# Wide modulation slices, w_out by rows for one-block parts, and another order of scores and sample norm, in a two-layer trunk step with PEER

**Trace summary.** How to read it: one execution, slowest core, us unless ns; L and a number is a source line. 1 busy time by engine, 2 the same in 40 slices (tenths; PEclk the granted TensorE clock), 3 DMA queues, 4 the chain that set the end, 5 groups by cost and what they waited for, 6 DMA issues and landing times.

```text
span 4276.8 us, 39635 instructions
## 1 busy us (share of the span) xinstructions
PE 2210.7 (52%) x11309; PEld 1055.4 (25%) x11309; DVE 2684.9 (63%) x6848; ACT 1078.3 (25%) x3593; POOL 2434.5 (57%) x2564
## 2 busy tenths in 40 slices
PE   6667657667853332334653488636933333333333
PEld 4544344435420000002440134404500000000000
DVE  3545865887566766766456755566567666766663
ACT  1231323322332221222123222222322222222221
POOL 0034534545567776776257655464577776777775
PEclk9778778678875565556776699768965655555556
DMA  9577999898999999999899999999999999999998
GB/s 296 183 283 275 351 341 351 297 362 325 394 364 409 409 409 404 409 408 403 290 398 404 409 362 359 349 406 393 364 390 409 409 409 399 403 403 400 409 406 319
DMA packets 576516, 1578.52 MB, mean 369 GB/s; under 512 B 49843, under 2 KB 237187, under 8 KB 576168
## 3 DMA queue, kind: packets, MB, share of 16 engines
q0 software_dynamic: 368640, 1342.34, 80.6%
q1 hardware_dynamic: 183570, 212.74, 14.6%
q10 hardware_dynamic: 24086, 20.92, 1.4%
HBM read 1549.63 MB, written 26.18 MB: 368 GB/s over the span
## 4 chain that ended last, share of the span: by engine, by line
DMA 31%; PE 26%; DVE 14%; POOL 12%; issue 11%; ACT 3%; SPq 2%; POOLq 0%; ACTq 0%; DVEq 0%
DMA v_ring<-in_peer_v_dram,idx_v 18%; PE ps_box L1063 10%; PE ps_v L977 8%; POOL v_ring L892 7%; DMA u_ring<-in_peer_u_dram,idx 6%; DVE u_ring L1770 4%; POOL u_ring L882 4%; DMA w_slots<-in_peer_keys_dram 3%; PE ps_box L1216 2%; DVE HT L2025 2%; DMA w_slots<-in_w_out_odd_dram 1%; SPq L455 1%; DMA w_slots<-in_w_in_odd_dram 1%; SPq L457 1%; PE ps_box L1013 1%
## 5 line engine op out<-in xcount | busy, mean ns | idle before, releaser
L1770 DVE CUSTOM_DVE_ANT_0 u_ring<-u_ring,h_cur 128x1024 f32<-128x1024 f32 x1280 | 1533.2, 1217 | 692.2 <-DMA u_ring<-in_peer_u_dram,idx 675.1
L882 POOL DMA_INDIRECT u_ring<-in_peer_u_dram,idx x1280 | 1214.4, 949 | 1069.5 <-DVE act_v L1770 535.4
L977 PE MATMUL ps_v<-v_ring,w_diag 128*32 128x512 f32 x5088 | 1002.9, 930 | 1561.8 <-DMA v_ring<-in_peer_v_dram,idx_v 1407.9
L892 POOL DMA_INDIRECT v_ring<-in_peer_v_dram,idx_v x1264 | 1204.9, 953 | 748.1 <-PE ps_v L977 383.5
L977 PEld LDWEIGHTS ps_v<-v_ring,w_diag 128*32 128x32 f32 x5088 | 188.6, 146 | 2298.5 <-issue 1676.1
L1063 PE MATMUL ps_box<-HT,w_slots 128*128 128x128 f32 (+2 forms) x1728 | 477.9, 440 | 51.5 <-ACT AR L1624 21.0
L1348 ACT ACTIVATE w_v<-w_tok 32x4 f32<-32x4 f32 x1280 | 265.5, 207 | 805.2 <-DVE w_tok L1828 773.7
L1063 PEld LDWEIGHTS ps_box<-HT,w_slots 128*128 128x128 f32 x1728 | 295.3, 216 | 238.8 <-issue 138.4
L1358 ACT ACTIVATE idx_v<-idx 32x4 uint32<-32x4 uint32 x1280 | 265.5, 207 | 238.3 <-PE ps_v L977 223.4
L1364 ACT ACT_TABLE_LOAD x79 | 101.4, 1283 | 310.6 <-DVE act_v L1770 297.9
L1779 DVE TENSOR_TENSOR w_diag<-w_v,eye 128x128 f32<-128x128 f32 x320 | 92.2, 288 | 131.3 <-ACT w_v L1348 115.2
(11 more groups left out here) (195 smaller groups left out, 2226.9 us busy)
## 6 DMA issues: line engine op xcount, KB each, us to landing
w_slots<-in_peer_wq_dram SPq DMA_DIRECT2D x48, 1024.0 KB
w_slots<-in_w_mod_dram SPq DMA_DIRECT2D x34, 1024.0 KB
u_ring<-in_peer_u_dram,idx POOLq DMA_INDIRECT x1280, 12.4
v_ring<-in_peer_v_dram,idx_v POOLq DMA_INDIRECT x1272, 12.4
w_slots<-in_w_in_odd_dram SPq DMA_DIRECT2D x16, 1024.0 KB
w_slots<-in_w_out_odd_dram SPq DMA_DIRECT2D x12, 1024.0 KB
v_ring<-in_w_mod_dram SPq DMA_DIRECT2D x11, 1024.0 KB, 12.0
s_buf<-sc ACTq DMA_DIRECT2D x78, 128.0 KB, 5.9
```

Source lines behind the costliest of these rows:

```text
L882: pool.indirect_dma_start(out=u_ring[:, k % NU, :], out_offset=None, in_=u_rows, in_offset=bass.IndirectOffsetOnAxis(ap=idx[:, h % 2, k:k ...
L892: pool.indirect_dma_start(out=v_ring[:, k % NV, :], out_offset=None, in_=v_rows, in_offset=bass.IndirectOffsetOnAxis(ap=idx_v[:, h % 2, k: ...
L977: last = nc.tensor.matmul(ps_v[QUARTER * q:QUARTER * q + QUARTER, 512 * half:512 * half + 512], w_diag[:, c % GROUPS, q, :], ring[:, (r - ...
L1770: nc.vector.tensor_tensor_reduce(u_ring[:, k % NU, :], u_ring[:, k % NU, :], h_cur[:, :], 1.0, 0.0, ALU.mult, ALU.add, act_v[:, h % 2, k:k ...
```

**Timings so far.**

| | us |
|---|---|
| time before, median of 3 runs (4268.29 to 4273.79) | 4270.0 |
| time of the profiled execution | 4278.58 |
| its span | 4276.8 |
| VectorE busy | 2684.9 (63%) |
| GpSimd busy | 2434.5 (57%) |
| TensorE busy | 2210.7 (52%) |

**Computes.**

```python
def modulation(l, cond):                       # w_mod: (2, 1024, 6 * 1024)
    m = jax.nn.silu(cond) @ w_mod[l] + b_mod[l]
    return m.reshape(cond.shape[0], 1, N_MOD, D_MODEL)

for l in range(DEPTH):
    mc = modulation(l, c_ctx[None, :]); ms = modulation(l, c)
    hc = rms_norm(xc, norm_mix_g[l]) * (1 + mc[:, :, 1]) + mc[:, :, 0]      # hs likewise
    # layer 0: concat(silu(layer_norm(conv(a))), attention) @ w_out; samples read the context keys too
    # layer 1: concat(2-D Fourier, short gated convolution) @ w_out
    xc = xc + mc[:, :, 2] * oc
    hc = rms_norm(xc, norm_ffn_g[l]) * (1 + mc[:, :, 4]) + mc[:, :, 3]
    xc = xc + mc[:, :, 5] * peer(hc, peer_wq[l], peer_keys[l], peer_u[l], peer_v[l])

# peer, for a block of 128 tokens, 8 heads:
q = (xb @ wq).reshape(n, 8, 2, 128);  s = einsum('nhpd,hpkd->nhpk', q, keys)
# 16 best of each half, 16 best of their 256 sums -> eidx, gate (8 heads x 16 rows for each token)
act = gelu(einsum('nhkd,nd->nhk', u_tab[eidx], xb))
out = einsum('nhk,nhkd->nd', gate * act, v_tab[eidx])
```

**Modification.**

- A w_mod slice is 256 rows by 1,024 columns instead of 1,024 rows by 256 columns. It takes 8 products of 256 columns, in four groups of output partitions instead of two, and four slices add up to one modulation vector in one bank; VectorE adds the bias once for each vector (layer 0).
- In parts of one block (all but the last three sample blocks) w_out comes by 256 rows and all 1,024 columns, each slice 4 products of 512 columns added up in one box. In layer 0 the slices of the attention's rows go first, one behind the mean product and one behind the variance product of the convolution's norm; the convolution's rows follow.
- The context's first scores: ScalarE handles four slices before the first softmax instead of two, three slices move behind the first 16 rows, and the sample's first norm comes without rows between its blocks. SyncE loads the sample's x and its modulation rows earlier and starts the sample's w_in before the last score stores.

```diff
+OUT_ORDER = (2, 3, 0, 1)
...
+        def wide_view(slot):
+
+            return slot_view(slot).rearrange("p c n -> p (c n)").rearrange("p (c n) -> p c n", c=2)
+
+        def mod_src(l, s):
+
+            return T["w_mod"][l].rearrange("(a c p) n -> a p c n", a=4, p=P)[s % 4][:, :, s // 4 * D:s // 4 * D + D]
...
+            if key[0] == "wmod":
+                sp.dma_start(wide_view(slot), mod_src(key[1], key[2])).then_inc(w_landed[slot], 16)
+            elif key[0] == "wout" and key[3] == 0:
+                sp.dma_start(wide_view(slot), src.rearrange("(a c p) n -> a p c n", a=4, p=P)[key[4]]).then_inc(w_landed[slot], 16)
+            else:
+                sp.dma_start(slot_view(slot), src.rearrange("(c p) n -> p c n", p=P)[:, :, col:col + WC]).then_inc(w_landed[slot], 16)
...
+                    if s == 4 and (l, g) == (0, CTX):
+                        bc_in(0, SMP)
+                        x_in(0, SMP, 0, 1)
...
+            x_in(0, SMP, 1, 4)
...
-            mix_in(0, SMP)
+            even_in(SMP)
             prep_end(0, CTX, 0)
             later_in(0)
-            even_in(SMP)
             later_weights(0)
...
-            def mod_product(out, l, s):
-
-                w = weight(pe, ("wmod", l, s))
+            def mod_product(out, l, s, start, stop):
+
+                weight(pe, ("wmod", l, s))
+                w = wide_view(weights[("wmod", l, s)][0])
                 ct = cond_t.rearrange("p (g c) -> p c g", g=2)
-                for c in range(DC):
-                    for j in range(2):
-                        last = nc.tensor.matmul(out[32 * j:32 * j + 2, :], ct[:, c, :], w[:, c, j * P:(j + 1) * P],
-                                                start=(c == 0), stop=(c == DC - 1))
+                for c in range(2):
+                    for j in range(4):
+                        last = nc.tensor.matmul(out[32 * j:32 * j + 2, :], ct[:, 2 * (s % 4) + c, :], w[:, c, j * MC:(j + 1) * MC],
+                                                start=(start and c == 0), stop=(stop and c == 1))
                 return last
...
                     rows(rate(0, g, "conv_norm", q) // 2)
+                    if q == 0:
+                        out_part(0, g, 1 if ready else 0)
...
+            def out_part(l, g, n):
+
+                s = OUT_ORDER[n]
+                weight(pe, ("wout", l, g, 0, s))
+                w = wide_view(weights[("wout", l, g, 0, s)][0])
+                if n == 0:
+                    if l == 0:
+                        given(pe, ("oT", g, 0))
+                    else:
+                        given(pe, ("gb", g, 3))
+                    fill(pe, ("out", l, g))
+                box = ps_box[boxes[("out", l, g)][0]]
+                for half in range(2):
+                    for c in range(2):
+                        last = nc.tensor.matmul(box[:, 512 * half:512 * half + 512], cat(0)[:, 2 * s + c, :],
+                                                w[:, c, 512 * half:512 * half + 512],
+                                                start=(n == 0 and c == 0), stop=(n == 3 and c == 1))
+                    if n == 3 and half == 0:
+                        last.then_inc(S("out_half"), 1)
+                if n < 3:
+                    last.then_inc(S("wout_read"), 1)
+                else:
+                    filled(last, ("out", l, g))
+
             def mix_out(l, g, q):
                 lo, hi = PARTS[g][q]
...
             def mix_out(l, g, q):
                 lo, hi = PARTS[g][q]
+                if q == 0:
+                    for n in range(2 if l == 0 else 0, 4):
+                        if n == 2 and l == 0:
+                            pe.wait_ge(S("cat_a", g), 4)
+                        elif n == 2:
+                            given(pe, ("ffT", g, 3))
+                        out_part(l, g, n)
+                        if n >= 2:
+                            rows(rate(l, g, "out", q) * 2)
+                    return
                 if l == 0:
...
-            enter(0, 0, CTX)
+            scores(0, CTX, 0, 0, 4)
+            exps(0, 0)
+            exps(1, 1)
             take_h(0)
 
             start(0)
-            third(0, 0, CTX)
-            scores(0, CTX, 0, 4, 8)
+            scores(0, CTX, 0, 4, 5)
+            load_s(2, 2)
             rows(TOPK)
+            scores(0, CTX, 0, 5, 8)
+            norm(0, SMP, "hT")
             all_stored(0, CTX, 0)
-            norm(0, SMP, "hT")
             even_a(SMP)
...
+            def mod_vector(part, m):
+
+                dve.wait_ge(S("mod_in", part), 16 * 8)
+                dve.wait_ge(S("wmod_read", 0), 4 * m + 4)
+                at = MC * (m - MOD_SLICES[part][0] // 4)
+                src = mod_bank(m)
+                for j in range(4):
+                    row = mod_at(part, "row")[32 * j:32 * j + 2, at:at + MC]
+                    ins = nc.vector.tensor_tensor(row, src[32 * j:32 * j + 2, :], mod_at(part, "bias")[32 * j:32 * j + 2, at:at + MC], ALU.add)
                 ins.then_inc(S("mod_taken"), 1)
-                if is_scale(s):
-                    dve.wait_ge(S("mod_taken"), s + 1)
-                    scaled(mod_at(part, "row"), at, mod_at(part, "gain"), s).then_inc(S("mod_row"), 1)
-
...
                 dve.wait_ge(S("bc_gate", l, g), 16)
+                if q == 0:
+                    rows(rate(l, g, "out", q) * 3)
+                    key = ("out", l, g)
+                    dve.wait_ge(S("out_half"), mixer(l, g) + 1)
+                    for half in range(2):
+                        at = slice(512 * half, 512 * half + 512)
+                        box = take(dve, key) if half else ps_box[boxes[key][0]]
+                        ins = nc.vector.tensor_tensor(small(half)[:, :], box[:, at], BC[:, 2, at], ALU.mult)
+                        if half:
+                            give(ins, key)
+                            given(dve, key)
+                        else:
+                            chain(ins)
+                        last = nc.vector.tensor_tensor(XM[:, 0, at], XM[:, 0, at], small(half)[:, :], ALU.add)
+                    last.then_inc(S("x_mixed", l, g), 1)
+                    rows(rate(l, g, "out", q))
+                    return
                 n = 0
                 for s in range(4):
                     for b in range(lo, hi):
...
-            rows(TOPK)
-            norm(0, SMP, "hT")
+            rows(TOPK - 1)
+            norm(0, SMP, "hT", beside=False)
+            rows(1 + 4 * rate(0, SMP, "norm"))
             even_a(SMP)
```

More of the change, by code:

```diff
@@ L40 @@
 QUARTER = P // 4
+MC = D // 4
 V_LAG = 8
@@ L90, in behind, with mixer @@
     return seg - 1, r + ROWS - TOPK - V_LAG
+def mixer(l, g):
+    return 2 * l + g
 def plan_boxes():
@@ L135, in mix @@
                 keys.append(("mean", g, q))
+                if q == 0:
+                    keys.append(("out", l, g))
                 keys.append(("var", g, q))
-            for s in range(4):
+            elif q == 0:
+                keys.append(("out", l, g))
+            for s in range(4 if q else 0):
                 for b in range(lo, hi):
@@ L152, in plan_boxes @@
     mix(1, SMP)
-    return {k: (n % BOXES, n // BOXES) for n, k in enumerate(keys)}
+    plan, uses, box = {}, [0] * BOXES, 0
+    for k in keys:
+        if k[0] == "var" and k[2] == 0:
+            box = plan[("mean", k[1], 0)][0]
+        plan[k] = (box, uses[box])
+        uses[box] += 1
+        box = (box + 1) % BOXES
+    return plan
 def plan_weights():
@@ L182, in mix @@
                     mod(part)
-            for s in range(4):
-                order.append((("wout", l, g, q, s), ("out", l, g, s, hi - 1), 1))
+            for n in range(4):
+                if q == 0:
+                    order.append((("wout", l, g, q, OUT_ORDER[n]), ("wout_read", 3 * mixer(l, g) + n + 1) if n < 3 else ("out", l, g), 1))
+                else:
+                    order.append((("wout", l, g, q, n), ("out", l, g, n, hi - 1), 1))
             for s in range(8):
@@ L451, in load_weight @@
                 sp.wait_ge(S("wmod_read", before[0][1]), before[0][2] + 1)
+            elif before is not None and before[1][0] == "wout_read":
+                sp.wait_ge(S("wout_read"), before[1][1])
             elif before is not None:
@@ L632, in rows_out @@
             def rows_out(part, first, end):
-                for j in range(2):
-                    row_home(0, first, j, mod_at(part, "row"), P * 4 * (first - MOD_SLICES[part][0] // 4), end - first)
+                for j in range(4):
+                    row_home(0, first, j, mod_at(part, "row"), MC * (first - MOD_SLICES[part][0] // 4), end - first)
             def later_in(part):
                 at = HEADS * WC * part
-                bias = T["b_mod"][1, at:at + HEADS * WC].rearrange("(k j n) -> j k n", j=2, n=P)
@@ L657, in later_out @@
                 if part != 1:
-                    sp.wait_ge(S("later_row"), 4 if part == 0 else 8)
-                for j in range(2):
```

(42 more changed lines are left out.)

120 lines of the change are left out of this document (54 added, 66 removed).

**Predicted.** Bounds: in the opening a chain of waits through successive engines; in layer 0's sample mixer, well-filled engines and DMA. Savings of 34, 7 + 5, 4 and nothing made about 50 us, 48 after rounding: 4222 us, range 4185 to 4256.

**Effect.** The edit saved 1.1% of the run time.

The changed kernel takes 4229.7 us (median; 4222.2 to 4232.6) against 4271.9 us of the kernel before: 42 us less. The ratio on record is 0.9892, with a 95% interval from 0.9879 to 0.9904; the quotient of these two medians is 0.9901. The two profiled spans are 46 us apart (4276.8 and 4230.8).

The account below looks back on a forecast made before the run.

Parts of the forecast that it names:

- Opening: Before the sample mixer, no gathers beneath: 34 us less in all, expected to reach the end one for one.
- The earlier arrival of the first eight modulation slices: Opening: 4 KB instead of 1 KB packets load 8.4 MB in about 21 us for 29, 8 us less.
- Products in four output groups: Context's attention: eleven modulation slices at 1.85 us or more each take half the time, 10 us less.
- w_out beside the norm: Opening: half of 16.5 us of w_out products moves into the norm's waits, partly delaying the variance; 6 us less.
- Order of scores and loads: Opening: the 19.7 us wait for score weights may lose 10 by changed order and earlier loads.
- Sample's first block: Sample mixer, layer 0: eight modulation slices and w_out give 7 + 5 us.
- Last sixteen slices: From 600 us on, with DMA 95% busy, these modulation slices give perhaps 4 of 14 us.
- Layer 1: The second layer's part of the kernel: the change gives nothing there.
- The rival, gathers moved so that DMA idles early: First segment: DMA idles, the later gather stage can't give it back; 4285 us. Chance of slower 0.06.

**Why the prediction held, and which of its terms were wrong.**

The forecast was 4222 us (4185 to 4256), 48 us less; measured were 4229.7 us, 42 less, a ratio of 0.9892 (0.9879 to 0.9904). That the sum came out so near is in part luck, since two errors met: the order of scores and the sample mixer of layer 0 were given 26 us, for which the traces show no lasting gain, and layer 1 was given none and gave 14.

The main cause, outright: in the opening, wide modulation slices put the mean product of the convolution's norm 16 us earlier, and attention rows of w_out that run inside that norm saved another 7 us behind it; and layer 1 became 14 us shorter because w_out now loads in 4 KB packets. The 14 us are shown by a pair of runs: with the same new products loaded in 1 KB pieces (and two transfers a slice) the kernel took 4254.7 us (0.9953 of the kernel before), with two transfers a slice in 4 KB pieces 4240.8 (0.9919). The difference, 14 us, is the size of the pieces alone, and in the two traces all of it arises in layer 1. The 7 us are shown too: with w_out by columns in both layers they were gone. The 16 us are wide modulation's by elimination: with w_out by columns the mean product was still 17 us earlier than before, and with the old order of scores and loads put back 20; wide modulation itself was not taken back. These three make 37 of the 42 us; where the rest arises can't be told from single traces.

- **Opening, 34 us predicted, 30 measured in the pair of traces, 23 without the order of scores.** The earlier arrival of the first eight modulation slices was put at 8 us, from 8.4 MB at 293 and at 407 GB/s; the transposes that need them came 4.7 us earlier. Loading 1 KB pieces moved them back by 6.1 us, two transfers of 4 KB pieces not at all, so the piece size is the reason. But it wasn't the rate of a full DMA: between 10 and 28 us the DMA before was only two to eight tenths busy, while SyncE took 27.05 us to issue four of the loads; in 4 KB pieces it took 4.42. The step was read from a mean over 100 us.
- **Products in four output groups, 10 us predicted for the context's attention.** The prediction halved the time of a slice, and that is what the rows show: 1.05 us for 1.92 at the upper clock level (2.4 GHz; of the eleven slices that it priced at 1.85 us or more, three stand at 1.77). At the same mean clock the term held: with the old order of scores and loads put back the attention took 37.9 us, for 49.8 before, both at a granted clock of 0.81, which is 11.9 us less. The changed kernel's own trace shows 8.3 us (41.5 us, clock 0.66), and two kernels with the same products there 6.1 (43.7 us, clock 0.58): what the prediction left out is the clock, which fell to its lower level in the midst of the attention and took 3.6 and 5.8 us back. With every product issued twice the clock stayed at 0.88, and the attention still took 45.7 us; so TensorE's time carries most of the 11.9. The Trainium skill, "TensorE: Matmul & The Clock Gate", Part 1, says that the chip gates this clock by how busy the engine has been; the doubled products, with the highest clock of all the traces there, agree. VectorE's waits for each slice, 18.1 us before and 1.9 after, looked like a cause and weren't: put back alone they made the attention 41.7 us long, at the same clock as the 41.5. Some 1.7 us less of VectorE's modulation work are in the rows; the last 2.4 us stay open.
- **w_out beside the norm, 6 us predicted, 6.7 measured**: from the mean product to the second norm 25.8 us for 32.5. With w_out by columns in both layers that stretch was 32.6 us again.
- **Order of scores and loads, 10 us predicted, none in the time.** With the old order put back the kernel took 4228.4 us (0.9891). The gap between the traces did grow by 7.6 us there, to 30.4, but fell back to 25.8 us by the dot product of the 32nd gathered row: the rows that were moved stand in that stretch, and VectorE was busy for 29.9 us of it, for 16.4 before.
- **Sample's first block, 12 us predicted, none net.** From the last transpose of its first norm to its second norm the gap went from 30.4 to 29.5 us. Its w_out did give 3 us. The eight modulation slices gave nothing: a slice took 1.89 us for 3.58, but the scores behind it then ran at the lower clock (granted 0.50 for 0.94) and took 2.50 us for 1.45; and doubled products did not lengthen the stretch.
- **Last sixteen slices, 4 us predicted.** The gap grew from 29.5 to 36.0 us behind them and was 32.2 us where layer 1 begins; with a scatter of 8 us between single traces there, no gain can be read from that.
- **Layer 1, nothing predicted, 14 us measured.** This is the step that the prediction had wrong. It took a DMA that is full for one that has nothing to give, and did not ask how two queues share it. The context's mixer there waits for w_out with the gathers in flight, 33.6 us of the chain before and 26.0 after. In those stretches the gathers and the weights get the same number of packets through: 1348 and 1348 in 16 us before, 659 and 663 in 12 us after. Beside gathered rows of 4 KB, weights in 1 KB packets get 23% of the two queues' bytes (89 GB/s), in 4 KB packets 51% (210 GB/s). The Trainium skill, "DMA: Bandwidth & Descriptors", under "Queues, rings and completion order", states that each DMA engine takes turns between queues packet by packet; the equal counts agree, though the page's packet holds some 9 to 17 descriptors and the profile counts one for each 1 KB or 4 KB piece of the weights. From the context's first norm of layer 1 to the end the traces of the six kernels that load w_out there in 4 KB packets need 2262.7 to 2270.4 us, those of the four with 1 KB packets 2274.9 to 2282.6, whatever their products: the new products with 1 KB packets needed 2282.6 us, for 2280.5 before. The gathers lose bytes in these stretches (307 GB/s before, 202 after) and the kernel still gains; why they don't cost it back isn't shown.
- **The rival, gathers moved so that DMA idles early**, did not come: from the last transposes of the sample's first norm to the dot product of the 64th gathered row the DMA share was 0.79 before and after, and the gather stage stayed at 406 GB/s (407 before).

The terms do not add up exactly in single traces: kernels with the same instructions differ by about 8 us between 575 and 1060 us.

**What to carry to other kernels.**

A weight load that runs beside gathers should come in packets as long as theirs: here it won bandwidth from them by packet size (210 GB/s for 89), even though it saved almost no DMA time itself (14.1% of the span for 14.6%). Where a load is late, look at how long its queue takes to issue the loads ahead of it, and not only at the DMA. Before a shorter product on TensorE is counted as gain, look at the granted clock of what stands behind it, and compare two traces at like clock; and a DMA share read for one step should be taken from that step's own microseconds, not from a mean over 100.

**What the runs showed of the hardware.**

- Two DMA queues that both had work throughout shared the engines by packets, not by bytes: 1348 to 1348, 659 to 663, 1686 to 1682 and 678 to 679 packets in four kernels, at 79 to 25% and about 51 to 51% of the engines' time.
- Issuing 4 MB of loads took SyncE 27.05 us (before) and 28.44 us (1 KB pieces, new products) in 1 KB pieces, 4.42 us (changed) and 5.64 us (two transfers a slice) in 4 KB pieces.
- A second transfer for the same bytes cost up to 11 us over the whole kernel (0.9919 against 0.9892, with intervals that touch); neither the opening nor the context's w_out of layer 1 shows it, so its place isn't known.
- TensorE's clock took back part of the shorter work: the same attention with the same products took 37.9 us at a granted clock of 0.81 and 43.7 at 0.58; with doubled products the clock was 0.88 and it took 45.7.
